# Order of loads on the sync engine at the head of the first mixer: each weight tile as soon as its place is free, the modulation weights behind it

## What was changed

The sync engine's program is put in another order; no transfer is added or dropped, and no other engine's program is touched. Job 3's tile is issued ahead of modulation groups 0 and 1. Groups 2 and 3 no longer stand ahead of job 4's tile: from job 4 on, each weight tile is followed by one modulation group, so that group n - 2 stands behind tile n (before: group n behind tile n, from 4 on), and the last group, 7, is issued after tile 9 in place of tile 7. Every wait on a semaphore stays as it was.

```diff
             load(2)
+            load(3)
             load_mod(0)
             load_mod(1)
-            load(3)
             sp.wait_ge(E("rhs_split"), 8)
             sp.dma_start(w(T)[:, 0:512], a["sgu_w"]).then_inc(E("sgu_in"), 16)
             sp.dma_start(w(T + 1)[:, 0:512], a["sgu_ln"]).then_inc(E("sgu_in"), 16)
-            load_mod(2)
-            load_mod(3)
             for n in range(4, NJOBS1):
                 load(n)
-                if n < 8:
-                    load_mod(n)
+                if n < 10:
+                    load_mod(n - 2)
```

## The program it belongs to

```python
def first_block(x, c, w_mod, b_mod, norm_mix, w_in, w_out, ...):
    c_act = jax.nn.silu(c)
    mod = c_act @ w_mod[l] + b_mod[l]                 # 1024 -> 6 * 1024
    sh1, sc1, gt1, sh2, sc2, gt2 = [m[:, None, :] for m in jnp.split(mod, N_MOD, axis=-1)]
    h = rms_norm(x, norm_mix[l]) * (1.0 + sc1) + sh1
    p = h @ w_in[l]                                   # 1024 tokens x 1024 -> P_IN
    p_a, p_b, p_c = jnp.split(p, [P_A, P_A + P_B], axis=-1)
    y_a = chunked_sgu(p_a, ...)                       # z = gelu(p_a); u, v = split(z); v layer-normed, mixed over tokens
    y_b = rg_lru_block(p_b, ...)                      # xr, yg = split(p_b); xr through a causal convolution
    y_c = rwkv7_time_mix(p_c, ...)
    y = jnp.concatenate([y_a, y_b, y_c], axis=-1) @ w_out[l]
    x = x + gt1 * y
    h = rms_norm(x, norm_ffn[l]) * (1.0 + sc2) + sh2
    x = x + gt2 * conv_glu_ffn(h, ...)
    return rms_norm(x, norm_final)
```

## The kernel as it stood

| what | value |
| --- | --- |
| time, median of 3 runs (lowest to highest) | 2663.54 us (2661.97 to 2664.75) |
| the profiled execution: its own time, and its span | 2664.73 us, 2662.9 us |
| busy share: TensorE, VectorE, ScalarE, GpSimd | 93%, 55%, 33%, 33% |
| TensorE busy of the 20 us from 60, 80, 100, 120, 140 us | 20.00, 11.02, 18.05, 20.00, 20.00 us |
| granted TensorE clock in the same five stretches | 0.99, 0.86, 0.88, 1.00, 1.00 |
| share of the span on the chain that ended last: TensorE | 80% |
| a group of modulation weights (2048 KB): issue to landing, median of 10 | 8.7 us |

### Its profile

How to read it: one execution, slowest core, us unless ns; L and a number is a source line. 1 busy time by engine, 2 the same in 40 slices (tenths; PEclk the granted TensorE clock), 3 DMA queues, 4 the chain that set the end, 5 groups by cost and what they waited for, 6 DMA issues and landing times.

```text
span 2662.9 us, 36956 instructions
## 1 busy us (share of the span) xinstructions
PE 2486.4 (93%) x15164; PEld 1455.5 (55%) x15164; DVE 1452.2 (55%) x1697; ACT 876.1 (33%) x1082; POOL 871.6 (33%) x494
## 2 busy tenths in 40 slices
PE   5899999999889999999998889999888999999996
PEld 2555558886445555555554556675344555555552
DVE  5764666773486630566325687355486640466413
ACT  3255422221144520445213222321155531354303
POOL 0212110000236531555215767201226532455320
PEclk7999999999989999999998889989999999999998
DMA  7611020000301133111312612300111122211311
GB/s 322 236 41 44 17 107 3 3 3 16 118 9 64 48 105 125 64 48 59 118 69 104 103 48 70 136 1 24 56 72 48 64 87 104 87 64 48 118 33 63
DMA packets 53497, 196.29 MB, mean 74 GB/s; under 512 B 5585, under 2 KB 15313, under 8 KB 50385
## 3 DMA queue, kind: packets, MB, share of 16 engines
q1 hardware_dynamic: 45552, 176.38, 19.5%
q10 hardware_dynamic: 7776, 17.56, 1.9%
HBM read 164.55 MB, written 29.36 MB: 73 GB/s over the span
## 4 chain that ended last, share of the span: by engine, by line
PE 80%; DVE 10%; issue 2%; POOL 2%; DMA 2%; ACT 2%; SPq 0%; ACTq 0%; DVEq 0%; POOLq 0%
PE pt L1138 15%; PE pt L1144 15%; PE pt L1141 15%; PE pt L1680 11%; PE pt L573 7%; PE pt L411 3%; PE pt L714 2%; PE pt L2391 2%; PE pt L2397 2%; PE pt L2394 2%; DVE work L536 1%; PE pt L344 1%; DMA work<-in_w_mod 1%; PE pt L332 1%; PE pt L397 1%
## 5 line engine op out<-in xcount | busy, mean ns | idle before, releaser
L1088 POOL TENSOR_TENSOR slots<-work,weights_rounded 128x512 bf16<-128x512 f32 (+2 forms) x234 | 420.7, 1798 | 598.5 <-ACT weights_rounded L1247 309.0
L1141 PE MATMUL pt<-work,weights_rounded 128*128 128x512 bf16 x1248 | 334.8, 386 | 0.0
L1138 PE MATMUL pt<-rounded,weights_rounded 128*128 128x512 f32 x624 | 210.1, 453 | 15.8 <-POOL slots L1088 10.2
L1138 PE MATMUL pt<-rhs_rounded,weights_rounded 128*128 128x512 f32 x624 | 210.2, 453 | 12.0 <-POOL slots L1088 7.8
L573 PE MATMUL pt<-work 64*64 64x64 f32 (+5 forms) x4512 | 208.0, 240 | 6.5 <-DVE work L536 5.5
L1138 PE MATMUL pt<-hidden_rounded,weights_rounded 128*128 128x512 f32 x704 | 207.2, 427 | 0.4
L573 PEld LDWEIGHTS pt<-work 64*64 64x64 f32 (+3 forms) x4512 | 188.7, 138 | 26.0 <-DVE work L536 7.7
L1141 PEld LDWEIGHTS pt<-work,weights_rounded 128*128 128x128 bf16 x1248 | 100.1, 99 | 169.0 <-issue 98.1
L1144 PE MATMUL pt<-hidden_rounded,slots 128*128 128x512 bf16 x704 | 179.9, 387 | 0.0
L1141 PE MATMUL pt<-slots,weights_rounded 128*128 128x512 bf16 x704 | 174.4, 381 | 0.0
L1144 PE MATMUL pt<-rounded,slots 128*128 128x512 bf16 x624 | 171.2, 390 | 0.0
(11 more groups left out here) (368 smaller groups left out, 4112.2 us busy)
## 6 DMA issues: line engine op xcount, KB each, us to landing
work<-in_w_up SPq DMA_DIRECT2D x64, 512.0 KB, 4.0
work<-in_w_down SPq DMA_DIRECT2D x32, 704.0 KB, 4.0
work<-in_w_mod SPq DMA_DIRECT2D x10, 2048.0 KB, 8.7
slots<-in_w_in SPq DMA_DIRECT2D x31, 512.0 KB, 3.6
slots<-in_w_up SPq DMA_DIRECT2D x24, 512.0 KB, 4.8
x_scratch<-work ACTq DMA_DIRECT2D x16, 512.0 KB, 2.6
work<-x_scratch SPq DMA_DIRECT2D x16, 512.0 KB, 8.0
slots<-in_w_v SPq DMA_DIRECT2D x10, 512.0 KB, 4.3
```

Of the source, the lines that this page charges most:

```text
L1088: did(pool, pool.tensor_tensor(dst, raw, high.bitcast(F32), ALU.subtract), name)
L1138: pe.matmul(out, whi[:, k * P:k * P + P], rhs_hi(k), start=first and k == ks[0], stop=False, skip_group_check=True)
L1141: pe.matmul(out, top_half(whi)[:, k * P:k * P + P], rhs_lo(k), start=False, stop=False, skip_group_check=True)
```

## Forecast, written ahead of the run

The prediction took TensorE to be bounded by one late weight tile, job 4's: 10.9 us of wait plus 1.4 us of clock give 12.3 us, 2663.5 - 12.3 = 2651.2, called 2651.5 us, between 2648 and 2657.5.

## Timing with the edit

The kernel needs nearly the same time, 0.36% less.

The changed kernel takes 2653.35 us (median of 7 runs, 2648.52 to 2654.25) against 2661.97 us for the kernel before in the same comparison (7 runs, 2660.16 to 2664.75): a ratio of 0.9964 with a 95% interval of 0.9952 to 0.9976. That is 8.6 us by the medians, 6.4 to 12.8 us by the interval (the ratio's two ends times 2662 us), about a third of a per cent. The profiled execution of the changed kernel spans 2651.0 us, 11.9 us less than the one before.

A forecast was written before the change was run, and what follows sets the result against it.

The forecast's parts named there:

- The tile's way: Job 4's weight tile: leaves at about 75.1 us, lands by 83.4, split ready at 88 to 88.5, before TensorE's 91.0.
- The clock's part: First vA products on TensorE after its wait: without the gap, the lower clock level there gives back about 1.4 us.
- wait and clock together: TensorE at the first vA products: 10.9 us of wait plus 1.4 us of clock, 12.3 us gained.
- The step that missed: VectorE, reducing 24 tiles ahead of the normalization, was to be through some 2 us before xr1's convolution needs it.
- a slower transfer: Modulation groups 5, 6 and 7 behind tiles 7, 8 and 9: slower transfer would eat a little of the gain.
- The way to the other side: VectorE waits 8.7 us each for groups 5, 6 and 7: costs 26.1 us, ends at 2677; slower had chance 0.03.
- the strongest rival: VectorE waits whole landings for groups 5, 6 and 7, 26.1 us against 12.3, ending at 2677; slower: 0.03.

## Looking back

### Why the prediction was right, and where a step of it missed

**The main cause is the place of one weight tile in the sync engine's order.** Before, job 4's tile could be loaded from 75.1 us on, but stood behind two modulation groups that wait for VectorE; it left at 89.5 us, and TensorE waited 10.9 us for its split. With the change it leaves at 75.2 us and TensorE does not wait. With that tile's move alone the kernel took 2649.3 us, against 2662.7 before; with the move of job 3's tile alone it took 2662.9. So the whole gain is this tile's as far as these runs can tell, as the forecast had it.

**The tile's way was counted rightly.** It was to be ready at 88 to 88.5 us with TensorE needing it at 91.0. GpSimd ended its split at 89.04 us and TensorE's first vA product started at 91.27, so the margin held, with 2.2 us.

**The clock's part was about right.** The forecast gave 1.4 us for the first vA products behind the gap, which ran at the lower clock level. The two rows that it compared (2.05 us for eight products and 0.95 later) give 1.1 us; the next eight, in the chain of the kernel before, make it 1.5:

```profile
103.99 1.35 PE pt L2432 x8
...
109.91 0.93 PE pt L2432 x8
```

Up to vA1's gelu the gain is 11.8 us against the 12.3 forecast for wait and clock together. The changed execution was 0.6 us behind already ahead of the gap, where its first gelu starts at 80.86 us instead of 80.25, so that the gap itself gave 12.4: 10.9 for the wait and 1.5 for the clock.

**The step that missed: VectorE was to be ready some 2 us before xr1's convolution.** It was 4.3 us late (129.99 us against 125.71). The forecast named a slower transfer as the risk; what failed was the length of VectorE's own reductions. In the kernel before, VectorE waited 16.0 us in all between its first reduction at 77 us and its second convolution: 4.72 us directly ahead of that convolution, and these four earlier waits (in the brackets).

```profile
89.47 1.23 DVE L2687 CUSTOM_DVE_ANT_0 work<-work 128x1024 f32<-128x1024 f32 x1 [0.33 <-DMA work<-in_w_mod]
...
100.65 3.91 DVE L2700 SCALAR_TENSOR_TENSOR work<-pt,par,work 128x1023 f32<-128x1023 f32 x3 [6.14 <-ACT work L2558]
...
119.36 1.23 DVE L2687 CUSTOM_DVE_ANT_0 work<-work 128x1024 f32<-128x1024 f32 x1 [2.49 <-DMA work<-in_w_mod]
...
126.67 0.43 DVE L2714 BATCH_NORM_STATS2 small<-work 128x6 f32<-128x256 f32 x1 [2.28 <-ACT work L2551]
```

The changed kernel has one wait there, of 2.34 us, so 13.6 us were won on VectorE's row. xr1 came 11.8 us earlier, which would have left 1.8 us to spare, about the forecast's 2. But five of the reductions took 3.27 to 3.29 us, against two of 3.27 and 3.39 before and 1.22 us undisturbed; three more at some 2.05 us each are 6.1 us, and 1.8 less 6.1 is the 4.3 us of delay.

The long reductions are those that start while GpSimd is at a split. In the six profiles, 20 of the 192 reductions of modulation tiles after 76 us start inside a split or a run of two; those 20 took 2.35 to 3.39 us, and all others 1.22 or 1.23. One of them can be followed line by line in the changed kernel:

```profile
94.17 3.24 POOL L2363 TENSOR_TENSOR slots<-slots,weights_rounded 128x1024 bf16<-128x1024 f32 x1 [5.14 <-ACT weights_rounded L2518]
```

The split runs from 94.17 to 97.41 us; the reduction that starts at 95.22 us ends at 98.49, about one undisturbed reduction after the split's end. The Trainium skill says in "SBUF — State Buffer", section "Who interferes with whom", that a VectorE instruction with two inputs in SBUF contends with a GpSimd instruction that reads SBUF, and that the later one is blocked for as long as the first holds the shared port. By that rule the reduction, which reads its tile and the activated `c` from SBUF, would end 1.2 us after 97.41, at 98.6 us, and the trace agrees (98.49). Bringing the loads forward had brought the splits forward too, into the stretch where VectorE reduces without a pause; in the kernel before, the splits at 99.46 and 127.80 us fell where VectorE waited, convolved or did the statistics.

That VectorE's row is what held the convolution is shown by taking four reductions out from in front of it: the convolution then started at 125.98 us, waiting for xr1 again, and the third mixing tile (VectorE's step behind the third product of the spatial mixing) was added 5.1 us earlier. Little of that arrived at the end: 2652.3 us against 2653.4, inside the scatter. In that trace the eight products behind TensorE's last wait at the mixing took 3.67 us (granted clock 0.66 from 160 to 165 us) where they took 2.11 us with the full change (1.00 from 165 to 170 us), and 2.0 us of the 5.1 were left at the last gate product.

**The size.** 12.3 us were forecast and 8.6 measured, with an interval of 6.4 to 12.8. That the time of 2651.5 us came nearer, to 1.9 us, was in part luck: it was worked out from 2663.5 us, the median of three runs, and that of seven is 2662.0. The 4.3 us that VectorE was late would make up the difference, but it is not shown that they do. In the two profiled executions the lead falls from 11.8 us at vA1's gelu to 8.0 at the third mixing tile, and is back at 11.0 by 348 us. The first sixteen products behind the last wait at the mixing took 6.8 us before and 3.9 in the changed kernel, since in the execution before TensorE ran at the lower level of its clock for ten microseconds behind its waits at the mixing, and in the changed one for a shorter part of five. The first two lines are the kernel before (length, then busy time of TensorE, its weight loads, VectorE, ScalarE and GpSimd, granted clock, DMA share, GB/s):

```profile
170.00:175.00 5.00, 2.83 (x5) 1.08 (x4) 4.86 (x7) 1.11 (x1) 0.00 (x0) 0.50 0.00 0
175.00:180.00 5.00, 5.00 (x13) 2.44 (x13) 2.91 (x5) 1.84 (x2) 0.00 (x0) 0.51 0.00 0
```

and the next is the changed kernel at the same work:

```profile
160.00:165.00 5.00, 3.49 (x4) 1.18 (x4) 4.86 (x7) 0.84 (x2) 0.00 (x0) 0.66 0.00 0
```

The changed kernel waits no less there (5.6 us against 4.2). The profiled execution of the kernel before was also slow for its kernel, 2664.7 us against a median of 2662.0. Without those 2.9 us the two profiles would differ by 9.0 us instead of 11.9 (an estimate), near the 8.6 measured. With job 3's tile alone moved, which changes neither the time nor the mixing, the granted clock was 1.00 and 0.66 in the 5 us stretches from 170 and 175 us. So how much the clock takes there differs between executions with the same work, and which part of the 3.7 us is VectorE's and which is the scatter of the clock stays open. Two runs bear on it without deciding it: with the four reductions out of the way the kernel took 1.0 us less than with the full change, and with job 4's tile alone moved, where VectorE was only 0.9 us late, 4.1 us less; neither is told apart from the full change.

**The way to the other side did not come.** By the strongest rival VectorE was to wait a whole landing of 8.7 us for each of groups 5, 6 and 7, 26.1 us in all. It waited 2.34 us for group 5, which was issued at 107.55 us and landed 7.25 us later while VectorE was still reducing others, and it waited for neither of the other two, issued at 118.79 and 124.11 us and reduced from 133.94 us on.

### What to carry to other kernels

An engine that issues transfers in program order makes each of them as late as the latest wait ahead of it (89.5 us instead of 75.2 here): put a transfer whose place is free, and which the bounding engine needs next, ahead of one that waits for a slower engine. The gain is the wait that ends, and it lasts only until the next engine in the chain becomes the later one, so before counting the gain in full, add up that engine's idle time up to the point where it is needed (16.0 us here, of which 13.6 could be won). When loads move forward, what they trigger on other engines moves too, and it can fall on work that it slows (three more long reductions here, 6.1 us).

### What the runs showed of the hardware

A reduction of 128x1024 float32 on VectorE took 1.22 us alone and up to 3.4 us when it started inside a GpSimd split of the same size; where the two overlap is set by the order of the loads, not by the work on either engine. TensorE's clock behind its waits at the mixing was granted at the lower level (1.2 GHz) for about ten microseconds in the profile before (0.50 and 0.51 in two stretches of 5 us) and for less in the one with only job 3's tile moved (1.00 and 0.66), although both wait about the same there (4.2 and 5.1 us), so a few microseconds of a profile at such a place are no verdict on a change.
